# GLA projections from unnormalised x with the root applied on eviction, and column groups for two small products

### What is the reference?

```python
def rmsnorm(x, g):
    y = x * lax.rsqrt(jnp.mean(x * x, axis=-1, keepdims=True) + RMS_EPS)
    return y * g

def gla_mixer(x, w_in, w_a2, b_a, out_norm, w_out):      # x is already rmsnorm(h, gla_norm), 256 x 1024
    q, k, v, r, a = jnp.split(x @ w_in, [512, 1024, 2048, 3072], axis=-1)   # a has 16 columns
    log_a = jax.nn.log_sigmoid(a @ w_a2 + b_a) / 16.0
    o = gla_chunked(q, k, v, log_a)                      # 4 heads, decay-weighted q k^T scores, then v
    o = rmsnorm(o, out_norm)
    return (o * jax.nn.silu(r)) @ w_out

h = x
h = h + gla_mixer(rmsnorm(h, gla_norm), ...)             # layer 0
h = h + hier_moe(...)                                    # 32 experts, 6 MB of weights each
h = h + fox_mixer(...)                                   # layer 1, with a shared K/V
h = h + hier_moe(...)
return rmsnorm(h, final_norm)
```

### Which lines change?

`x` is turned without being normalised. The inverse root is spread over the partitions by a product with ones (`g_rb`, `rstd_bc`), and multiplied in when the query, key and decay products are evicted (now VectorE's work); the value eviction and the gate activation take it by token. The decay product is done in four column groups of 32, whose partial sums lie on four partition ranges; the second product sums them, with `wa2` repeated four times. The score products are issued by head, four blocks of queries in a row, each in its own column group. Two small loads move to ScalarE's queue, and the 12 products of the identity at the start are left out. (One hunk, on two semaphores of the overflow phase, is left out here.)

```diff
--- before.py
+++ after.py
@@ -88,7 +88,7 @@
         add([f"m{l}_log", f"m{l}_pos"], ([4, 5], [6, 1])[l])
 
     add([f"g_{x}" for x in X_JOBS], [0, 1, 2, 3])
-    add(["g_a", "g_gain"], [4, 5])
+    add(["g_a", "g_rb", "g_gain"], [4, 5, 3])
     add(["g_q0", "g_q1", "g_k0", "g_k1"], [6, 7, 0, 1])
     add(["g_z0", "g_z1"], [2, 3])
     add(["g_v00", "g_v01", "g_cum0", "g_cum1", "g_v10", "g_v11"], [4, 5, 6, 7, 0, 1])
@@ -199,10 +199,11 @@
         slot = sb("slot", [P, SLOTS])
         limits = sb("limits", [P, KMAX])
         gains = sb("gains", [P, 6, DC])
-        wa = sb("wa", [P, DC, RANK])
+        wa = sb("wa", [P, DC, SLOTS])
         wf = sb("wf", [P, DC, FH])
-        wa2 = sb("wa2", [RANK + 1, QKW])
-        aT = sb("aT", [RANK + 1, T])
+        wa2 = sb("wa2", [P, QKW])
+        aT = sb("aT", [P, T])
+        rstd_g = sb("rstd_g", [P, TC])
         bf = sb("bf", [P, FH])
         wr = sb("wr", [P, 2, DC, GROUPS + NE])
         br = sb("br", [P, 2, GROUPS + NE])
@@ -543,10 +545,10 @@
             for t in range(TC):
                 small_load(h[:, t, :], x[0, t * P:(t + 1) * P, :], f"x_in{t}")
             small_load(gains[:, 0, :], gla_norm[0].rearrange("(p c) -> p c", c=DC), "gains_in")
-            small_load(out_gain[:], gla_out_norm[0].rearrange("h (u p) -> (h u) p", p=P), "outg_in")
-            small_load(wa[:], gla_w_in[0].rearrange("(p c) n -> p c n", c=DC)[:, :, 2 * QKW + 2 * VW:], "wa_in")
             cols(0, gla_w_in[0], 0)
-            small_load(wa2[0:RANK, :], gla_w_a2[0], "wa2_in")
+            sp.wait_ge(sem("wa2_zero"), 1)
+            for j in range(JB):
+                small_load(wa2[SLOTS * j:SLOTS * j + RANK, :], gla_w_a2[0], "wa2_in")
             small_load(wa2[RANK:RANK + 1, :], gla_b_a, "wa2_in")
             cols(1, gla_w_in[0], QKW)
             for i in range(4):
@@ -587,7 +589,8 @@
             step(g.memset(ident[:], 0.0))
             g.affine_select(out=ident[:], in_=ident[:], compare_op=ALU.not_equal, fill=1.0, base=0,
                             pattern=[[-1, P]], channel_multiplier=1).then_inc(sem("ident_ready"), 1)
-            g.memset(aT[:], 1.0).then_inc(sem("aT_ones"), 1)
+            g.memset(wa[:, :, RANK:], 0.0).then_inc(sem("wa_zero"), 1)
+            g.memset(wa2[:], 0.0).then_inc(sem("wa2_zero"), 1)
             step(g.memset(upto[:], 1.0))
             g.affine_select(out=upto[:, 0:P], in_=upto[:, 0:P], compare_op=ALU.is_ge, fill=0.0, base=0,
                             pattern=[[1, P]], channel_multiplier=-1)
@@ -781,22 +784,31 @@
 
 
             pe.wait_ge(sem("ident_ready"), 1)
-            stay_awake(PS[:, 7, :], WAKE["start"])
             for t in range(TC):
-                turn_x("g", t)
+                pe.wait_ge(sem(f"x_in{t}"), 16)
+                turn("g", t, h8)
             b = fill("g_a")
+            pe.wait_ge(sem("wa_in"), 16)
+            pe.wait_ge(sem("wa_zero"), 1)
             await_evacuated(pe, *[f"g_{x}" for x in X_JOBS])
-            pe.wait_ge(sem("wa_in"), 16)
-            for c in range(DC):
-                mm = pe.matmul(b[0:RANK, 0:T], wa[:, c, :], xT[:, c, :], start=(c == 0), stop=(c == DC - 1))
+            for g in range(DC // JB):
+                for j in range(JB):
+                    mm = pe.matmul(b[SLOTS * j:SLOTS * (j + 1), 0:T], wa[:, JB * g + j, :], xT[:, JB * g + j, :],
+                                   start=(g == 0), stop=(g == DC // JB - 1))
             full(mm, "g_a")
+            b = fill("g_rb")
+            pe.wait_ge(sem("consts_ready"), 1)
+            pe.wait_ge(sem("g_rstd_spread"), 1)
+            for t in range(TC):
+                mm = pe.matmul(b[:, t * P:(t + 1) * P], upto[:, P:2 * P], rstd_d[:, t, :], start=True, stop=True)
+            full(mm, "g_rb")
             b = fill("g_gain")
             pe.wait_ge(sem("outg_in"), 16)
             full(pe.transpose(b[:, 0:DC], out_gain[:], ident[0:DC, 0:DC]), "g_gain")
             down_cols(["g_q0", "g_q1"], 0, xT)
             down_cols(["g_k0", "g_k1"], 1, xT)
-            await_evacuated(pe, "g_a")
-            pe.wait_ge(sem("wa2_in"), 32)
+            pe.wait_ge(sem("aT_ready"), 1)
+            pe.wait_ge(sem("wa2_in"), 16 * (JB + 1))
             for t in range(TC):
                 b = fill(f"g_z{t}")
                 full(pe.matmul(b, aT[:, t * P:(t + 1) * P], wa2[:], start=True, stop=True), f"g_z{t}")
@@ -814,14 +826,15 @@
             along_cols(["g_v10", "g_v11"], 3, xT)
             bs = [fill(f"g_s{hh}") for hh in range(GH)]
             pe.wait_ge(sem("qs_ready"), 1)
-            for b in range(NRB):
-                pe.wait_ge(sem("kb_ready"), b + 1)
-                c0 = 0 if b < 4 else P
-                q0 = RB * (b % 4)
+            for b0 in (0, 4):
+                pe.wait_ge(sem("kb_ready"), b0 + 4)
+                c0 = 0 if b0 == 0 else P
                 for hh in range(GH):
-                    mm = pe.matmul(bs[hh][q0:q0 + RB, c0:c0 + RB * (b + 1)], qs[:, hh, RB * b:RB * (b + 1)],
-                                   kb[b][:, hh, :], start=True, stop=True)
-                    if b == NRB - 1:
+                    for b in range(b0, b0 + 4):
+                        q0 = RB * (b - b0)
+                        mm = pe.matmul(bs[hh][q0:q0 + RB, c0:c0 + RB * (b + 1)], qs[:, hh, RB * b:RB * (b + 1)],
+                                       kb[b][:, hh, :], start=True, stop=True)
+                    if b0 == 4:
                         full(mm, f"g_s{hh}")
             along_cols(["g_r00", "g_r01"], 4, xT)
             await_evacuated(pe, *[f"g_s{hh}" for hh in range(GH)])
@@ -1133,18 +1146,14 @@
                 return a.activation(dst, dst, ACT.Ln, bias=1.0)
 
 
-            roots("g")
+            act.dma_start(wa[:, :, 0:RANK], gla_w_in[0].rearrange("(p c) n -> p c n", c=DC)[
+                :, :, 2 * QKW + 2 * VW:]).then_inc(sem("wa_in"), 16)
+            act.dma_start(out_gain[:], gla_out_norm[0].rearrange("h (u p) -> (h u) p", p=P)).then_inc(sem("outg_in"), 16)
             act.wait_ge(sem("gains_in"), 16)
             for t in range(TC):
                 freed(take_turned("g", t, xT, 0), f"g_xT{t}1")
-            await_full(act, "g_a")
-            act.wait_ge(sem("aT_ones"), 1)
-            freed(a.copy(aT[0:RANK, :], bank("g_a")[0:RANK, 0:T]), "g_a")
-            for dst, n in ((qT, "q"), (kT, "k")):
-                for i in range(2):
-                    await_full(act, f"g_{n}{i}")
-                    freed(a.copy(dst[:, 2 * i:2 * i + 2, :], bank(f"g_{n}{i}").rearrange("p (u t) -> p u t", u=2)),
-                          f"g_{n}{i}")
+            roots("g")
+            act.wait_ge(sem("aT_ready"), 1)
             for t in range(TC):
                 await_full(act, f"g_z{t}")
                 softplus_minus(la[:, t, :], bank(f"g_z{t}")).then_inc(sem("z_soft"), 1)
@@ -1163,7 +1172,8 @@
             def gate(i):
                 for t in range(TC):
                     await_full(act, f"g_r{i}{t}")
-                    freed(a.activation(gate_r[:, t, i * HALF:(i + 1) * HALF], bank(f"g_r{i}{t}"), ACT.Silu), f"g_r{i}{t}")
+                    freed(a.activation(gate_r[:, t, i * HALF:(i + 1) * HALF], bank(f"g_r{i}{t}"), ACT.Silu,
+                                       scale=rstd_g[:, t:t + 1]), f"g_r{i}{t}")
 
             gate(0)
             for hh in range(GH):
@@ -1355,14 +1365,33 @@
                 scale(f"m{l}", 1)
 
 
-            for t in range(TC):
-                dve.wait_ge(sem(f"x_in{t}"), 16)
-                normalise("g", t)
+            dve.wait_ge(sem("x_in0"), 16)
+            mean_square(0)
             dve.wait_ge(sem("gains_in"), 16)
             for t in range(TC):
                 freed(take_half("g", t, 0, xT, 0), f"g_xT{t}0")
+            dve.wait_ge(sem("x_in1"), 16)
+            mean_square(1)
+            dve.wait_ge(sem("ident_ready"), 1)
+            for t in range(TC):
+                dve.wait_ge(sem("rstd_ready"), NORMS["g"] + t + 1)
+                step(v.reciprocal(rstd_g[:, t:t + 1], stat[:, 2, t:t + 1]))
+                ins = v.tensor_scalar(rstd_d[:, t, :], ident[:], rstd_g[:, t:t + 1], None, ALU.mult)
+            ins.then_inc(sem("g_rstd_spread"), 1)
+            await_full(dve, "g_rb")
+            freed(v.tensor_copy(rstd_bc[:], bank("g_rb")[:, 0:T]), "g_rb")
+            await_evacuated(dve, "g_rb")
+            await_full(dve, "g_a")
+            freed(v.tensor_tensor(aT[:], bank("g_a")[:, 0:T], rstd_bc[:], ALU.mult), "g_a")
+            await_evacuated(dve, "g_a")
+            v.tensor_scalar(aT[:], aT[:], ident[:, RANK:RANK + 1], None, ALU.add).then_inc(sem("aT_ready"), 1)
             await_full(dve, "g_gain")
             freed(v.tensor_copy(gains[:, 5, :], bank("g_gain")[:, 0:DC]), "g_gain")
+            for dst, n in ((qT, "q"), (kT, "k")):
+                for i in range(2):
+                    await_full(dve, f"g_{n}{i}")
+                    freed(v.tensor_tensor(dst[:, 2 * i:2 * i + 2, :], bank(f"g_{n}{i}").rearrange("p (u t) -> p u t", u=2),
```

(9 more changed lines are left out.)

### What does the profiler show before the change?

One profiled execution on the slowest core, in us unless ns is written; L12 is line 12 of the kernel. 1 busy time (PEld: TensorE's weight loads), 2 busy tenths in 40 slices (PEclk: granted clock), 3 DMA queues, 4 the chain that ended last, 5 costly groups with the idle time before them and its releaser, 6 DMA issues.

```text
span 1228.5 us, 12840 instructions
## 1 busy us (share of the span) xinstructions
PE 882.4 (72%) x5349; PEld 450.3 (37%) x5349; DVE 202.3 (16%) x524; ACT 144.6 (12%) x320; POOL 79.3 (6%) x143
## 2 busy tenths in 40 slices
PE   8999995657565655559999999983736565565656
PEld 6655542122222212125766874531312121222222
DVE  2051311010010101010212252420101010101102
ACT  1343200000000000000201162200000000000002
POOL 1000076000000000000000000460000000000000
PEclk9999998787787878878999999996969697877878
DMA  9853769999999999999994425599999999999995
GB/s 350 295 228 126 285 272 428 428 427 427 429 428 428 428 428 429 429 426 414 390 352 140 176 96 206 209 428 427 429 427 427 428 429 429 429 428 427 429 419 233
DMA packets 65615, 444.22 MB, mean 362 GB/s; under 512 B 11657, under 2 KB 11665, under 8 KB 45090
## 3 DMA queue, kind: packets, MB, share of 16 engines
q1 hardware_dynamic: 65058, 443.57, 87.7%
q10 hardware_dynamic: 512, 0.02, 0.0%
HBM read 442.51 MB, written 1.05 MB: 361 GB/s over the span
## 4 chain that ended last, share of the span: by engine, by line
DMA 47%; PE 46%; SPq 2%; issue 2%; DVE 2%; ACT 1%; DVEq 0%
DMA ring<-in_expert_w_down_dram 19%; DMA ring<-in_expert_w_up_dram 14%; DMA ring<-in_expert_w_gate_dram 14%; PE ps L925 9%; PE ps L727 9%; PE ps L948 6%; PE ps L739 6%; PE ps L767 5%; PE ps L910 2%; SPq L467 2%; PE ps L977 2%; PE ps L754 1%; PE ps L966 1%; PE ps L874 1%; SPq L463 1%
## 5 line engine op out<-in xcount | busy, mean ns | idle before, releaser
L925 PE MATMUL ps<-ring,area 128*32 128x512 f32 x1792 | 228.8, 669 | 172.3 <-DMA ring<-in_expert_w_up_dram 155.0
L948 PE MATMUL ps<-ring,area 128*32 128x512 f32 x1024 | 140.0, 705 | 110.6 <-DMA ring<-in_expert_w_down_dram 107.9
L925 PEld LDWEIGHTS ps<-ring,area 128*32 128x32 f32 x1792 | 63.8, 121 | 327.2 <-issue 319.7
L948 PEld LDWEIGHTS ps<-ring,area 128*32 128x32 f32 x1024 | 38.0, 127 | 198.0 <-issue 191.6
L1592 DVE TENSOR_TENSOR h<-h,ps 128x512 f32<-128x512 f32 x64 | 44.0, 688 | 300.6 <-PE ps L966 300.6
L977 PE MATMUL ps<-area,xn 128*128 128x128 f32 x512 | 65.5, 289 | 29.0 <-DVE area L1560 15.4
L1582 DVE TENSOR_TENSOR area<-area,ps 128x512 f32<-128x512 f32 x16 | 11.0, 688 | 431.9 <-PE ps L925 404.8
L977 PEld LDWEIGHTS ps<-area,xn 128*128 128x128 f32 x512 | 62.4, 202 | 40.8 <-DVE h L1592 25.3
L739 PE MATMUL ps<-ring,xT 128*128 128x512 f32 x160 | 69.9, 594 | 0.0
L966 PE MATMUL ps<-area 128*128 128x512 f32 x128 | 59.4, 605 | 0.0
L727 PE MATMUL ps<-xT,ring 128*128 128x256 f32 x256 | 55.8, 379 | 0.0
(11 more groups left out here) (236 smaller groups left out, 681.2 us busy)
## 6 DMA issues: line engine op xcount, KB each, us to landing
ring<-in_expert_w_down_dram SPq DMA_DIRECT2D x64, 2048.0 KB, 21.6
ring<-in_expert_w_gate_dram SPq DMA_DIRECT2D x62, 2048.0 KB, 20.1
ring<-in_expert_w_up_dram SPq DMA_DIRECT2D x62, 2048.0 KB, 22.4
ring<-in_gla_w_in_dram SPq DMA_DIRECT2D x6, 2048.0 KB, 19.3
ring<-in_kv_w_dram SPq DMA_DIRECT2D x4, 2048.0 KB, 20.2
ring<-in_fox_w_in_dram SPq DMA_DIRECT2D x4, 2048.0 KB, 19.7
ring<-in_gla_w_out_dram SPq DMA_DIRECT2D x2, 2048.0 KB, 11.0
area<-in_expert_w_gate_dram SPq DMA_DIRECT2D x2, 2048.0 KB, 10.5
```

What stands on the lines that cost most here:

```text
L925: mm = pe.matmul(PS[quarter(j), a, :], xgT[:, c, quarter(j)], ws[j][:, c, :], start=(c == 0), stop=(c == DC - 1))
L948: mm = pe.matmul(PS[quarter(j), 2 + half, :], hidT[:, f, quarter(j)], w, start=(f == 0), stop=(f == FC - 1))
```

### What were the times without the change?

| what | before |
|---|---|
| median of 3 runs | 1232.07 us (1231.45 to 1233.62) |
| the profiled execution's own time | 1230.21 us |
| its span in the trace | 1228.5 us |
| TensorE matmul busy | 882.4 us, 72% |
| VectorE, ScalarE, GpSimd busy | 202.3, 144.6, 79.3 us |
| DMA | 444.22 MB, mean 362 GB/s |
| mean granted TensorE clock | 0.874 |

### Faster or slower?

New time over old: 0.9971, so close to no change.

| what | before | after |
|---|---|---|
| median | 1232.60 us (12 runs, 1231.34 to 1234.76) | 1229.41 us (12 runs, 1226.09 to 1231.04) |
| the profiled execution's own time, its span | 1230.21, 1228.5 us | 1229.54, 1227.8 us |
| mean granted TensorE clock | 0.874 | 0.873 |

The ratio is 0.9971, 95% interval 0.9962 to 0.9980. On 1232.6 us that is faster by 2.5 to 4.7 us, with 3.6 in the middle. The forecast was 1226.5 us, 5.6 less than the 1232.07 known then, with a range of 1223.5 to 1229.8. The profiled execution of before is a quick one, 2.4 us under the median, so the two spans differ by only 0.7 us. Single traces are good here for the length of a stage, not for the size of the gain.

What follows compares the result with a forecast made beforehand. TensorE was taken to bound GLA, the weight stream to set the pace from the experts on. Gains of 4.4 us at the start and 1.9 at the scores made 6.3, less 0.8: 1226.5 us, range 1223.5 to 1229.8.

Steps and rivals of the forecast that it cites:

- TensorE is the bound through GLA: GLA up to the experts: TensorE stands in the chain almost without a gap, so savings come off the end one for one.
- The scores fall from 5.12 to about 3.2 us: GLA's score products in column groups: about 1.4 us for the first half, 1.75 for the second, winning 1.9 us.
- The decay product falls from 3.61 to about 1 us: Start of GLA: sixteen instructions of 256 columns took 3.61 us; four column groups at once need about 1 us.
- The query products start at about 12.0 us instead of 16.4: Start of GLA: unnormalised x is turned early, so the query products start at about 12.0 us, 4.4 us won.
- the roots ready for the spreading product at 11.4 us: Start of GLA: TensorE waits for squares, a root behind ScalarE's evictions and two diagonals, until near 11.4 us.
- It gave that product 0.4 us: Start of GLA: the spreading product, after the wait for the root, was put at 0.4 us.
- the forecast had about 4.2: Start of the kernel: x is there at 4.11 us, and unnormalised tiles can be turned from about 4.2 us.
- one load as a perhaps: Start of GLA, ScalarE: perhaps a table load in the wait for the root, within the estimate of 11.4 us.
- 0.8 us given back for a slower clock or late weights: Whole kernel: 0.8 us taken off the summed gain of 6.3 us for a slower clock or late weights.
- Half pace through all the query products: Query products without identity products ahead: 27.8 us for 13.9, time 1240 us; slower as an outcome had chance 0.03.
- Evictions moved to VectorE stay hidden: GLA's evictions on VectorE: they stay hidden behind products of 7 us.

### Why the gain was two thirds of the forecast one

The main cause of the measured gain of 3.6 us (ratio 0.9971, 0.9962 to 0.9980) is the new order of the score products. They fell from 5.12 to 2.74 us in the trace, and with that order alone in the old kernel the time fell by 3.2 us (2.0 to 4.4). The new start gives the rest. It began the query products 2.0 us earlier, where 4.4 had been forecast, and 1.1 us of that was left at the scores; with the new start alone, in the old score order, the time fell by 2.2 us (1.1 to 3.2). That the score order is the larger part rests on the traces, 2.4 us of 3.5; the intervals of the two times overlap.

In terms of the trace, the forecast had 4.4 us at the start, 1.9 at the scores and 0.8 given back, 5.5 in all. The traces have 2.0 at the start, 1.3 given back in the query and key products, 0.4 won unforecast in the second decay product and the value products behind it (1.72 for 1.91 and 13.73 for 13.93 us), and 2.4 at the scores, 3.5 in all.

- **TensorE is the bound through GLA, and what it gains there comes off the end one for one.** Right from the experts on. In eight traces of kernels whose experts' first products start from 155.07 to 161.49 us, what follows takes 1067.5 to 1069.0 us. Between GLA and the experts it is less sure: there the lead sank in the traces (see the end of this section).
- **The scores fall from 5.12 to about 3.2 us, 1.9 won.** Right and a little low: 2.74 us, 2.4 won. In the old order four products in a row shared a column group; now they lie in four different ones. The Trainium skill, "TensorEngine Tiling (Array Packing)", section Tiling Modes, says that tiles of a 128 x 32 division work independently; the trace agrees, with 2.74 us for the same 64 instructions.
- **The decay product falls from 3.61 to about 1 us.** The mechanism is right. It took 1.93 us in the changed kernel, at half pace, and 1.07 in two runs where TensorE's pace was full.
- **The query products start at about 12.0 us instead of 16.4.** This is the step that failed: they started at 14.43, 2.0 us won instead of 4.4. The order of the waits was as forecast, but the terms were too small. The forecast had the roots ready for the spreading product at 11.4 us, and that product began at 13.03, 1.6 late. It gave that product 0.4 us and it took 1.20, at half pace, 0.8 more. The roots were late for these reasons:
  - x came late. TensorE began to turn it at 4.89 us, where the forecast had about 4.2 from the one trace of before. In that trace VectorE took up x at 4.11 us, in the seven others, one of them with the old start too, at 4.60 to 4.85.
  - ScalarE loaded a table of 1.28 us twice, before its first eviction and before the root, where the forecast had one load as a perhaps. With x and the first load late, the last eviction ended at 10.39 us instead of 9.1. The Trainium skill, "ScalarE: Activation LUTs", section What ACT_TABLE_LOAD costs, has about 1283 ns for the load, as here, and about 1380 ns more for a drain; in this trace the second load starts 0.02 us after the eviction ahead of it ends, so here the drain isn't seen.

  Two more inputs stood close behind the roots, and the forecast asked of neither when it lands. The decay weights, moved to ScalarE's queue, took 9.35 us and came at 10.95. This delayed the decay product, but hardly the start: in the run with the old score order they came at 10.0, and the spreading product began at 13.10 all the same. And the first 2 MB weight piece, issued at 2.18 us, landed only near 13.7; before the change it had landed at 12.1. With the decay weights put back on SyncE's queue and the root's table loaded early, all else was ready by 11.6 us and TensorE waited for that piece until 13.28. With the small loads behind it moved away too, it landed at 12.9. So in no kernel with the new start could the query products have started at 12.0, however fast the roots came.
- **0.8 us given back for a slower clock or late weights.** Right in kind and too small, and the forecast had no working for it: the query and key products took 29.13 us for 27.82, 1.3 us more. The first of them took up to 795 ns each where the later ones take 379, at a granted clock that reads 1.00. Half pace through all the query products, the forecast's way to a slower kernel, did not come: it lasted about 2.6 us (an estimate, twice the 1.3 lost). What brings it stays open. With identity products ahead of the decay product, that product took 1.07 us, but the query and key products were slow again (29.58 us) behind a pause of 1.43 us; with the decay weights and the table mended they ran at full pace (27.89 us) behind a longer one, 1.68 us. No run puts the 12 identity products of the start back, so what leaving them out cost is not isolated.
- **Evictions moved to VectorE stay hidden.** Right: VectorE waits for TensorE before all four of them (25.9 us in sum), never the reverse.

Not settled is how much of GLA's lead is lost at the router. In the traced execution the lead sank from 3.43 to 1.80 us there, because the gather took 5.44 us at a granted clock of 0.53, for 3.81 us in the trace of before. It is not the change that decides this: of the seven traces without further identity products there, three have the quick gather and four the slow one. With identity products in the wait ahead of it the gather was quick and the experts started 1.6 us earlier, but the measured time moved by only 0.4 us, less than the intervals resolve. The medians (3.2 us apart) fit the lead of 3.43 ahead of the router better than the 1.80 behind it. Of before there is only one trace, of an execution 2.4 us quicker than its median; its x was early by half a microsecond, and its gather was one of the quick ones.

The runs also bound what the start was worth. With the decay weights back on SyncE's queue and the root's table loaded early the kernel took 1226.84 us (ratio 0.9951, 0.9935 to 0.9966), and with the five small loads moved behind the second weight piece as well 1224.82 us (0.9942, 0.9928 to 0.9956), 7.1 us under before. That is near the 6.3 us that the forecast had for the start and the scores together. Part of it may be the quick gather of that run, whose share is not isolated.

### What carries over to other kernels?

When a dependency is taken off the start of a kernel, list every input of the first instructions that it frees, each with its landing time. Here a small load at 10.95 us, a root behind two table loads at about 12.9 and the first weight piece at 13.7 stood close behind the wait that was removed, and kept the query products at 14.43 us. A first function that differs from the one that came first before can move a table load into the path. In the two runs with one dummy square root, made while ScalarE waited anyway, no table load stood between the evictions and the root. And take a landing time from more than one trace, for the same start had x half a microsecond apart in two.

Products that write different column groups should follow each other directly in the instruction stream. That was most of the gain here, and in the traces it cost nothing.

### What did the runs show of the hardware?

A 64 KB load of 64-byte rows took 3.9 us on SyncE's queue in the kernel before, 4.8 and 4.5 in the runs that put it back there, and 8.4 to 9.35 us on ScalarE's queue in the kernels with the new start, though it was issued 0.5 us or more earlier. The Trainium skill, "DMA: Bandwidth & Descriptors", section Issuing engines are not separate DMA queues, says that loads of all engines end up on the same 16 DMA engines and interleave. This agrees with the times: ahead of the weights on one queue the small load landed long before them, while on a queue of its own, beside the weights, it took about twice as long.

TensorE's pace after a pause at the start differs from one execution to the next. It was full for the decay product at 9.69 us in one run (1.07 us) and half at 9.77 us in another (1.94 us), with the same instructions and the same pause of 1.3 us ahead of both, and the granted clock reads 1.00 in both stretches. The gather behind the router shows the same with the clock visible: 3.81 us at a granted 1.00 in the trace of before, 5.44 at 0.53 in that of the changed kernel, with the same two waits ahead of it.
